# Each weight load as two transfers of 512 KB with rows of 4096 bytes, in a hybrid attention block on eight cores

**Profiler page.** The page is one execution under the profiler, slowest core; times in us unless marked ns, Lnnn a source line. Parts: engine busy times, 40 slices in busy tenths (PEclk is TensorE's granted clock), DMA queues, the critical chain, the costliest instruction groups (busy, mean ns, idle before and its releaser), DMA issues.

```text
span 292.8 us, 3575 instructions; the slowest of 8 cores (288.5 to 292.8 us)
## 1 busy us (share of the span) xinstructions
PE 249.5 (85%) x1446; PEld 152.0 (52%) x1446; DVE 170.1 (58%) x315; ACT 77.4 (26%) x136; POOL 1.7 (1%) x10
## 2 busy tenths in 40 slices
PE   5319978799999999999988999999569799887674
PEld 1207766588788877888466754543313233223122
DVE  1869999856970999999999988210130100301014
ACT  5532332556244722301240019600300000002000
POOL 1000000000000000000000000000000000000000
PEclk9999999999977999999999999999958999999999
DMA  6999999999999999989899999999999999999991
GB/s 152 315 324 327 329 340 330 343 337 329 331 346 346 343 341 308 323 259 298 289 329 322 363 328 348 337 349 340 356 339 349 323 321 338 344 347 331 337 356 49
DMA packets 13842, 93.80 MB, mean 320 GB/s; under 512 B 1537, under 2 KB 1921, under 8 KB 3458
## 3 DMA queue, kind: packets, MB, share of 16 engines
q1 hardware_dynamic: 13682, 93.45, 95.4%
q10 hardware_dynamic: 144, 0.13, 0.1%
HBM read 93.31 MB, written 0.26 MB: 320 GB/s over the span
## 4 chain that ended last, share of the span: by engine, by line
PE 37%; DVE 32%; DMA 23%; issue 4%; ACT 2%; SPq 1%; DVEq 0%
PE bank L708 35%; DMA ring<-in_units 23%; DVE ring L474 10%; DVE score L591 4%; DVE top L590 4%; DVE w_lo L507 2%; DVE decay L572 1%; DVE attn L615 1%; DVE kd L574 1%; DVE hg_qk L622 1%; DVE xT L522 1%; DVE hg_ef L624 1%; DVE h_lo L528 1%; ACT h_hi L328 1%; PE bank L963 1%
## 5 line engine op out<-in xcount | busy, mean ns | idle before, releaser
L474 DVE CUSTOM_DVE_ANT_0 ring<-ring,c_act,col 128x1024 f32<-128x1024 f32 x48 | 59.5, 1278 | 0.8 <-DMA ring<-in_units 0.6
L708 PE MATMUL bank<-h_hi,w_hi 128*128 128x512 f32 x72 | 31.4, 436 | 10.5 <-DVE h_lo L528 10.4
L682 DVE TENSOR_TENSOR u_in<-bank,col 128x512 f32<-128x512 f32 x4 | 2.8, 691 | 59.5 <-PE bank L1005 59.5
L708 PE MATMUL bank<-ring,uT 128*64 128x512 f32 (+1 forms) x136 | 29.0, 572 | 7.7 <-DVE uT L684 4.5
L708 PE MATMUL bank<-ring,h 128*64 128x512 f32 x128 | 31.4, 645 | 4.6 <-DVE h L675 3.2
L708 PE MATMUL bank<-h_lo,w_hi 128*128 128x512 f32 x72 | 29.9, 415 | 0.0
L708 PE MATMUL bank<-h_hi,w_lo 128*128 128x512 f32 x72 | 29.8, 414 | 0.0
L708 PE MATMUL bank<-ring,h_own 128*64 128x512 f32 (+2 forms) x160 | 26.4, 454 | 0.0
L507 DVE TENSOR_TENSOR w_lo<-ring,w_hi 128x1024 fp32r<-128x1024 f32 (+1 forms) x20 | 21.1, 1057 | 9.2 <-ACT w_hi L318 7.6
L708 PE MATMUL bank<-w_hi,h_hi 128*128 128x512 f32 x64 | 25.8, 403 | 0.0
L708 PE MATMUL bank<-w_hi,h_lo 128*128 128x512 f32 x64 | 25.0, 390 | 0.0
(11 more groups left out here) (207 smaller groups left out, 302.7 us busy)
## 6 DMA issues: line engine op xcount, KB each, us to landing
ring<-in_units SPq DMA_DIRECT2D x81, 1024.0 KB, 21.6
ring<-in_units SPq DMA_DIRECT2D x4, 900.0 KB, 18.5
xT<-in_xt SPq DMA_DIRECT2D x4, 512.0 KB, 7.4
ring<-in_units SPq DMA_DIRECT2D x2, 512.0 KB, 30.3
ring<-in_units SPq DMA_DIRECT2D x1, 768.0 KB, 14.2
con<-in_const SPq DMA_DIRECT2D x1, 610.0 KB, 15.6
out<-y SPq DMA_DIRECT2D x1, 128.0 KB, 1.7
out<-y ACTq DMA_DIRECT2D x1, 128.0 KB, 1.7
```

The source lines that it names most:

```text
L474: v.tensor_tensor_reduce(out=w, in0=w, in1=c_act[:], scale=1.0, scalar=col[:, V_BADA + f:V_BADA + f + 1], op0=ALU.mult, op1=ALU.add, accum ...
L708: return nc.tensor.matmul(out_, lhsT, rhs, start=start, stop=stop, skip_group_check=True)
```

**Timings so far.**

| | us |
|---|---|
| median of 3 runs | 305.0 |
| lowest and highest | 294.84, 305.21 |
| the profiled execution | 294.57 |
| its span (slowest core; all: 288.5 to 292.8) | 292.8 |

**Task.**

```python
T, D, FF = 512, 1024, 4096
mod = c_act @ w_ada + b_ada                      # w_ada: 1024 x 6144
shift1, scale1, gate1, shift2, scale2, gate2 = jnp.split(mod, 6, axis=-1)
h = rms_norm(x, norm1_g) * (1.0 + scale1[:, None]) + shift1[:, None]
proj = h @ w_in                                  # q_lat, a_k, a_v, k_idx, w_idx, b_q, b_f, b_i, b_g, gates
out_a = dsa_attention(...)                       # indexer, top-k of the keys, softmax
out_b = hgrn2_chunkwise(...) * jax.nn.silu(b_g)  # gated linear recurrence
merged = jax.nn.sigmoid(gate_a) * (out_a @ w_proj_a) + jax.nn.sigmoid(gate_b) * (out_b @ w_proj_b)
x = x + gate1[:, None] * (merged @ w_out)
h2 = rms_norm(x, norm2_g) * (1.0 + scale2[:, None]) + shift2[:, None]
y = jnp.square(jax.nn.relu(h2 @ w_mlp1 + b_mlp1)) @ w_mlp2 + b_mlp2
x = x + gate2[:, None] * y
```

**Patch.** Each weight unit lies in HBM as two blocks of [128, 1024] floats, each contiguous, and is loaded by two transfers on the same queue, one directly behind the other, both counted by the buffer's semaphore. A half row is 4096 bytes, for the four `p1` units 3600 and for `pe` 0 3072 (their blocks keep rows that start 4096 bytes apart). Consumers wait for both halves. The last unit's two transfers stay and now read one contiguous block each.

```diff
         def landed(kind, n):
             s = AT[kind, n]
-            return SLOT[s], (loaded[SLOT[s]], 16 * LOAD[s])
+            return SLOT[s], (loaded[SLOT[s]], 32 * LOAD[s])
...
                     for i in range(2):
                         w = slice(i * UNIT // 2, (i + 1) * UNIT // 2)
-                        sp.dma_start(ring[SLOT[s]][:, w], units[s][:, w]).then_inc(last_loaded[i], 16)
+                        sp.dma_start(ring[SLOT[s]][:, w], units[s][i]).then_inc(last_loaded[i], 16)
                     break
-                sp.dma_start(ring[SLOT[s]][:, 0:width], units[s][:, 0:width]).then_inc(loaded[SLOT[s]], 16)
+                w = width // 2
+                for i in range(2):
+                    sp.dma_start(ring[SLOT[s]][:, i * w:(i + 1) * w], units[s][i, :, 0:w]).then_inc(loaded[SLOT[s]], 16)
...
+    halved = np.zeros((len(ORDER), 2, P, UNIT // 2), np.float32)
+    for s, (kind, n) in enumerate(ORDER):
+        w = (2 * W1 if kind == "p1" else 1536 if (kind, n) == ("pe", 0) else UNIT) // 2
+        halved[s, :, :, 0:w] = units[s, :, 0:2 * w].reshape(P, 2, w).transpose(1, 0, 2)
+    units = halved
```

**Outcome.** Change in run time: +1.2%.

The kernel became slower by 1.15%: ratio 1.0115, 95% interval 1.009 to 1.014. The median of four runs is 298.72 us (298.06 to 306.44); the profiled execution took 298.06 us, against 294.57 before. Both kernels also ran in a slower state, in which cores of one die show a lower granted clock (305.0 and 305.21 us of the four runs before, 306.44 of the four after), and the ratio leaves these runs out. The slowest core is now core 6, with a span of 296.2 us.

A forecast was written before the change was run, and what follows sets the result against it. The prediction took the weight stream to bound the kernel: 294.6 us, plus 0 to 3 us for additional packets, minus 0 to 2 us for better reading of 512 KB blocks, gave about 295.5 us, range 289 to 305 us.

The forecast's parts named there:

- the stream is the limit: Where the change acts, the weight stream bounds the kernel: the load queue keeps the DMA engines busy 95.4% of the span.
- SyncE's issues are off the path: On the load queue's sequencer, 86 more issues at 0.43 us, 37 us, cost nothing; it waited 118.5 us for PE.
- some of a change of the rate is lost from sight where loads wait for buffers: From 94 to 150 us loads wait for buffers at 311 GB/s, so a better rate gains less.
- the rows that are 4096 bytes already say no: Input loads and last weight load: 4096-byte rows ran at 303 and 369 GB/s against 309 for 8192, so not slower per byte.
- 0 to 3 us for additional packets: Load queue: packets grow from 13682 to some 26,000, adding 0 to 3 us to 294.6 us.
- 0 to 2 for better reading: Weight loads: 0 to 2 us saved if the 512 KB blocks read a little better.
- held up by memory rather than by their own packets: DMA engines in the weight stream: memory limits them, as their share stays near 1 while the rate runs 303 to 330.
- The way to the other side: Weight stream: each added completion or row start costs 4% of rate, 330 to 317 GB/s, about 305 us; slower by over 2%: 0.23.

**Why the prediction was wrong in its size.**

**The main cause.** The stream of weights keeps the DMA engines busy for 96% of the span and sets the kernel's pace at its start and at its end, and each row that they move is a packet with a fixed cost beside its bytes. An engine took 309 ns (median) for a row of 8192 bytes, 159 for 4096 and 84 for 2048: 9 ns, and 150 ns for each 4096 bytes. These are the durations without a wait; 64% of the rows of 8192 bytes took exactly 309 ns and none less than 307. The change makes two rows of each. In the means, which hold the waits too, two rows of 4096 take 394.6 ns and one of 8192 takes 385.2, so 9.4 ns for each of 648 rows an engine: 6.1 us. The 86 additional completions per engine, 9.0 ns each, make 0.8 us. Less 1.0 us, because the 48 rows an engine that were 4096 bytes already took 218 ns in the mean before and 197 after, this is 5.9 us; measured, an engine's busy time went from 278.3 to 284.0 us, by 5.7. Of these 5.7 us, 3.5 reached the kernel's time.

**It was isolated.** A kernel with one transfer for each unit and rows of 4096 bytes, in the order in which the kernel before read HBM (256 bytes of padding behind each half row), took 1.015 times (1.0117 to 1.0183) as long as before, and one with a single transfer in the change's layout 1.0083 times (1.0022 to 1.0145); the change itself took 1.0115 times as long. Neither of these two kernels has a completion more than before. An engine was busy in them for 284.4 and 283.7 us, against 278.3 before, which comes from an earlier measurement. Rows of 2048 bytes in one transfer, three additional rows for each, took 1.0466 times as long, and an engine was busy for 297.2 us: 18.9 more than before. The same rows in four transfers for each unit, so with four times as many completions, added 3.8 us of busy time.

**Right: the stream is the limit, and SyncE's issues are off the path.** The slower stream set the loss, and the doubled issues showed no cost: SyncE's waits for TensorE shrank from 118.5 to 48.5 us, and the engines' share stayed 1.00 from 150 to 280 us. The price of the issues was too low, without harm: the forecast took 86 more at 0.43 us, 37 us, and SyncE's issues grew from 80.6 to 191.8 us in all, the median one for a weight load from 432 to 906 ns.

**Right: some of a change of the rate is lost from sight where loads wait for buffers.** 5.7 us more of busy time an engine made 3.5 us more of time (294.57 to 298.06 in the profiled executions). The chain of waits lagged by 0.94 us at 58 us, still by 0.94 at 234 us, and by 3.46 at the end: between, VectorE and TensorE set the pace from full buffers. From 94 to 150 us the rate was 322.5 GB/s before and 321.8 after in the mean of the cores, from 150 to 280 it was 339.0 and 333.4. The forecast used this only for a stream that gets faster; for a slower one it took nearly the whole span as stream.

**Wrong: "the rows that are 4096 bytes already say no".** This was the step that failed: the forecast asked whether a row of 4096 bytes is slower per byte, and took the answer from rates. With it failed the terms of 0 to 3 us for additional packets less 0 to 2 for better reading (their middles make 0.5 us, the forecast 0.9), where 3.5 us were measured and the rows and completions alone kept an engine busy for 6.9 us more. It compared windows of 1.5 to 3 us: 303 and 369 GB/s with rows of 4096 bytes, 309 with 8192. Such windows scatter by far more than the 1.7% by which the rate fell. After the change, when nearly all rows were at most 4096 bytes, the same three ran at 360, 295 and 324. And they weren't what they were taken for. In the first, from 10 to 12 us, 60 of the 104 rows were of 4096 bytes and 44 of 8192, which is 59% of the bytes. In the one with 369 GB/s, from 284 to 285.5 us, the 129 rows of 4096 bytes took 159.0 ns in the mean as in the median: nothing held them up, while the rows of 8192 bytes from 17 to 20 us took 424 ns in the mean, against 309. The rates differ by the waits, and not by the length of the rows. The answer was in the trace of before in another form: its own packets of 8192 and 4096 bytes took 309 and 159 ns in the median, and 2 x 159 is 9 more than 309.

**Wrong: "held up by memory rather than by their own packets".** The forecast read a share of the engines near 1 at a rate that runs from 303 to 330 GB/s as a memory that holds the engines up and so hides what they do for each row. Both add up. The mean less the median is 385.2 - 309 = 76 ns for a row of 8192 bytes, 38 for 4096, 19.5 for 2048: 76 to 78 for 8192 bytes in each case. The wait is a matter of bytes and stays the same; the 9 ns come on top for each row and aren't hidden behind it.

**The way to the other side** was named: an additional completion or row that holds an engine up. It was nearly all the row, and the size given, 4% of the rate and 305 us, was too large: the rate fell by 1.7%, and the time grew by 3.5 us to 298.06.

The Trainium skill (DMA: Bandwidth & Descriptors, "Where 436 GB/s comes from") gives each port 256 bits at 850 MHz, which is 27.2 bytes in a nanosecond. The trace agrees: 4096 more bytes took 150 ns, 27.3 in a nanosecond. The same page ("Why small descriptors are slow (HBM only)") has a fixed overhead of about 3 cycles for a packet, an estimate of 3.5 ns at 850 MHz; here the measurement decides, with 9 ns in three row lengths.

Open: why the same two transfers cut out of rows of 8192 bytes, not laid out contiguously, took 1.0553 times as long as before, though a row took the same 159 ns in the median; and what made a row of 8192 bytes take 560 ns when each unit was loaded by two transfers of 64 partitions.

**What to carry to other kernels.**

Where the DMA engines' share is 1.00, multiply: 9 ns for each additional row that an engine moves, by the rows an engine, is what shorter rows cost, even at 4096 bytes; here 688 more rows for each engine are 6.2 us of busy time by this rule, and the kernel became 3.5 us slower. Read such a term from the durations of single packets of both sizes, or from a rate over 100 us and more, and not from windows of a few microseconds. Then ask of each stretch whether the stream or the compute engines lead there: only the first pays.

**What the runs showed that was not expected.**

- A completion took an engine 9.0 ns, as much as the fixed part of a row; 86 more of them are 0.8 us of 284.
- Loads with 64 instead of 128 partitions ran at 230 GB/s over the span instead of 320, at a share of 99.6%, and the kernel took 408.41 us, 1.36 times as long as before. Half the bytes along the partitions isn't the same as half along the row.
- Two transfers that each take alternate 4096 bytes out of HBM took 5.5% longer than one transfer of all, and contiguous halves 1.15% (in another measurement).
- The time from issue to landing was 21.6 us for 1024 KB in rows of 8192 bytes, 17.8 for 512 KB in rows of 4096 and 10.5 for 256 KB in rows of 2048, and the share stayed at 1.00 in the long stretches all the same. The size of a transfer isn't all of it: 1024 KB in rows of 2048 bytes took 17.4 us.
- How long SyncE is held at an issue went with the rows and not with the number of transfers: with one transfer of 1024 KB for each unit the median was 432 ns for rows of 8192 bytes, 2327 for rows of 4096 and 2988 for rows of 2048, and with two transfers of whole rows 583 ns.
